# The spreading of expert results in one-pass products of a rounded part and its remainder

## The chip, the cores and the metric

One core of one Trainium2 chip runs one program. The metric is the device time of one execution in microseconds. All data are float32.

## What is computed

One layer of a hybrid model over 128 context tokens and 256 latent tokens (384 tokens, 1024 channels): a normed and modulated input projection, two groups of heads as forward and backward scans, an output projection, and then a mixture of experts in which each token takes 2 of the 8 experts of one of 4 groups. Only this last part bears on the change:

```python
comb = one_hot(ids) weighted by gate                 # (tokens, 32)
for grp in range(N_EXPERT_GROUPS):
    a = einsum('td,edf->tef', t, w_gate[sl])
    u = einsum('td,edf->tef', t, w_up[sl])
    act = silu(a) * u * comb[:, sl, None]
    out = out + einsum('tef,efd->td', act, w_down[sl])
```

An expert has three float32 matrices of 2 MB each (w_gate and w_up 1024x512, w_down 512x1024); all 32 experts are read, 192 MiB in all.

## The kernel before, in words

Everything up to the routing is as long as the experts' part, and the change does not touch it. In the input projection (L641) each weight and each input is held as a rounded part of type fp32r and its remainder, and three one-pass products replace one float32 product; the columns per instruction are 392.

The experts go in 16 pairs (`expert_pair` on TensorE, ScalarE and VectorE, a hardware loop over 15 and the last pair written out). Each expert has 64 slots, so a pair fills the 128 partitions. Of the order of the work in a pair:

- GpSimd gathers the rows of the tokens in the pair's 128 slots from memory (L571), TensorE turns them (L1004), VectorE and ScalarE copy them to SBUF (L1761, L1320). This is done for the next pair in the middle of the present one.
- TensorE makes the gate and then the up products (L1014), each expert of the pair in one half of the columns of the array. When the gate products are done VectorE writes the matrix `sel_t` (L1767): row i, column t is 1 where slot i holds token t.
- ScalarE's SiLU (L1324) and VectorE's product (L1770) give the activation, TensorE turns it (L1021), ScalarE copies it (L1328).
- TensorE makes the down products into two PSUM banks, 5 and 6 (L1029). VectorE copies bank 5 (L1774), ScalarE copies bank 6 (L1330), both into `e_y`, 128x1024, and each adds 1 to `y_half`.
- The spreading: TensorE waits for both halves and multiplies `sel_t` (128x384, the stationary side, 128 columns at a time) by `e_y` (512 columns at a time): six float32 products into the two PSUM banks 7 and 4 in turn (L1038). In the profile a float32 product is two instructions. VectorE adds each to the token sums `y_acc` (L1779). A product waits until the one two before it has been added (`acc_added`).
- Then come the gate products of the next pair.

SyncE loads the weights (`expert_load`, L475). There are six slots of 2 MB, one for each matrix of a pair, and a slot is loaded for the next pair as soon as the products that read it are done (`gate_mm`, `up_mm`, `down_mm`): gate and up of two experts, then down of two (tiles `ring_a`, `ring_b`, and `mix` and `kv` for the down matrices). Every partition reads 16 KB in one run. The first pair's weights are loaded before the loop.

After the loop VectorE scales the sums, adds the residual (L1811, L1812) and norms the rows, and they are stored.

Of the kernel before, what the change touches and what calls it, by code (L numbers as in the profile page):

```python
# [5 lines left out]
P = 128  # L6
D_MODEL = 1024
KD = D_MODEL // P
SEQ, DEC_SEQ = 128, 256
TOK = SEQ + DEC_SEQ  # L10
# [49 lines left out]
def hybrid_step(nc, x_t, xs_t, pos_t, params, masks, w_ada, w_in, w_out, h0_ssd, s0_dn, router, final_rows, w_gate, w_up, w_down,  # L60
                h2_dram, outs):
    fp32, fp32r = mybir.dt.float32, mybir.dt.float32r
    ALU = mybir.AluOpType
    ACT = mybir.ActivationFunctionType
    ctx = ExitStack()
    with ctx:
# [47 lines left out]
        def carve(start, *dims):  # L114
            n = 1
            for d in dims:
                n *= d
            v = temp[:, start:start + n]
            if len(dims) == 1:
                return v  # L120
            names = "abcd"[:len(dims)]
            return v.rearrange(f"p ({' '.join(names)}) -> p {' '.join(names)}", **{c: d for c, d in zip(names[1:], dims[1:])})

        ps = ctx.enter_context(nc.psum_tensor("ps", [P, 8, 512], fp32))
# [35 lines left out]
        for n, (a, w) in enumerate(proj_cols):  # L160
            for b in range(w // P):
                i = len(blocks)
# [183 lines left out]
        e_act = carve(5632, F_EXP)  # L346
        xg_by, e_act_by = xg.rearrange("p (i k) -> p k i", k=KD), e_act.rearrange("p (i f) -> p f i", f=FK)
        e_act_t = carve(6144, FK, P)
        e_y = carve(6656, D_MODEL)
        sel_t = carve(7680, TOK)  # L350
        iota_w = carve(8192, TOK)
        y_acc = carve(0, TT, D_MODEL)
        x2_sq = carve(4096, D_MODEL)
# [46 lines left out]
        y_half = sem("y_half")  # L400
        spread_mm = sem("spread_mm")
# [186 lines left out]
        def _(pe):  # L588
# [26 lines left out]
            for k in range(KD):  # L615
                last = nc.tensor.matmul(ps[:, 1, 0:TOK], mask("ones"), v_t[:, k, :], start=(k == 0), stop=(k == KD - 1))
# [13 lines left out]
            for n, (load, c, kind, i) in enumerate(blocks):  # L630
# [6 lines left out]
                for k in range(KD):  # L637
                    if n == 0:
                        pe.wait_ge(h1_ready, k + 1)
                    for x, (w, h) in enumerate(((w_hi, h1_hi), (w_lo, h1_hi), (w_hi, h1_lo))):  # L640
                        last = nc.tensor.matmul(ps[:, 2 + n % 3, 0:ROW], w[:, k, :], h[:, k, :],  # L641
                                                start=(k == 0 and x == 0), stop=(k == KD - 1 and x == 2))
                last.then_inc(block_mm, 1)
                if n == 9:
# [3 lines left out]
                    for t in range(TT):  # L648
                        for k in range(KD):
                            at = ROW_SEGS[min(t, 1)][0] + max(t - 1, 0) * P  # L650
                            last = nc.tensor.matmul(ps[:, 5, 64 * t:64 * t + 64], h1_t[:, k, at:at + P],
                                                    w_ab[:, k, :], start=(k == 0), stop=(k == KD - 1))
                    last.then_inc(tok_mm, 1)
                if kind == "z" and i == 3:
# [3 lines left out]
                    for t in range(TT):  # L658
                        for m, a, b, o in (("upper", 0, 16, 0), ("lower", 16, 32, 16), ("upper64", 32, 40, 32), ("lower64", 40, 48, 40),
                                           ("ones", 0, 32, 48), ("ones64", 32, 48, 80), ("first64", 32, 48, 96), ("last64", 32, 48, 112)):  # L660
                            last = nc.tensor.matmul(ps[:, 6, t * P + o:t * P + o + b - a], half_ones[m] if m in half_ones else mask(m), g_log[:, t, a:b], start=True, stop=True)
# [95 lines left out]
            for t in range(TT):  # L757
# [4 lines left out]
                for i, src in enumerate((k_t, v_t)):  # L762
                    for b in range(KD):
                        last = nc.tensor.transpose(ps[:, 2 * i + b // 4, (b % 4) * P:(b % 4 + 1) * P], src[:, b, t * P:(t + 1) * P], mask("ident"))
# [122 lines left out]
            for n in range(13):  # L887
# [3 lines left out]
                elif n == 4:  # L891

                    pe.wait_ge(sq_ready, 2)
                    for k in range(KD):
                        last = nc.tensor.matmul(ps[:, 6, 0:TOK], mask("ones"), y_sq[:, k, :], start=(k == 0), stop=(k == KD - 1))
# [63 lines left out]
            for n, k in enumerate((0, 4, 1, 5, 2, 6, 3, 7)):  # L959
                pe.wait_ge(h2_ready[k // 4], k % 4 + 1)  # L960
                for t in range(TT):
                    last = nc.tensor.matmul(ps[:, 5 + t, 0:N_ROUTE], h2_t[:, k, t * P:(t + 1) * P], router_sb[:, k, :],
                                            start=(n == 0), stop=(n == KD - 1))
            last.then_inc(lg_mm, 1)

            for t in range(TT):
                if t:
                    pe.wait_ge(h2t_ready, t)
                for b in range(KD):
                    last = nc.tensor.transpose(ps[:, 3 + b // 4, (b % 4) * P:(b % 4 + 1) * P], h2_t[:, b, t * P:(t + 1) * P], mask("ident"))  # L970
# [3 lines left out]
            for t in range(TT + 1):  # L974
                for u in range(min(t + 1, TT)):
                    last = nc.tensor.matmul(ps[:, 7, t * N_EXPERTS:(t + 1) * N_EXPERTS], mask("strict_up" if u == t else "ones"), any_e[:, u, :],
                                            start=(u == 0), stop=(u == min(t, TT - 1)))
            last.then_inc(rank_mm, 1)

            for t in range(TT):  # L980
                if t:
                    pe.wait_ge(x1t_ready, t)
                for b in range(KD):
                    last = nc.tensor.transpose(ps[:, 5 + b // 4, (b % 4) * P:(b % 4 + 1) * P], x1_t[:, b, t * P:(t + 1) * P], mask("ident"))
# [3 lines left out]
            for j in range(NPAIR):  # L988
                for t in range(TT):
                    last = nc.tensor.matmul(ps[:, 0, 8 * j:8 * j + 6], sel[:, t, 2 * j:2 * j + 2, :].rearrange("p e c -> p (e c)"),  # L990
                                            tg[:, t, j, :], start=(t == 0), stop=(t == TT - 1))
# [3 lines left out]
            for i in range(2):  # L995
                for k in range(KD):
                    last = nc.tensor.matmul(ps[:, 2 + 2 * i + k // 4, (k % 4) * P:(k % 4 + 1) * P],
                                            mod[:, 5 * KD + k, i:i + 1].to_broadcast([P, P]), mask("ident"), start=True, stop=True)
# [8 lines left out]
            def expert_pair(i, more):  # L1007
                pe.wait_ge(xgt_ready, i * 2 + 2)
                for n, done_sem in ((0, gate_mm), (1, up_mm)):
                    for e in range(2):  # L1010
                        pe.wait_ge(slot_in[2 * n + e], i * 16 + 16 * (n_loads[2 * n + e] + 1))
                    for k in range(KD):
                        for e in range(2):
                            last = nc.tensor.matmul(ps[64 * e:64 * e + 64, 2 + n, :], xg_t[:, k, 64 * e:64 * e + 64], slots[2 * n + e][:, k, :],  # L1014
                                                    start=(k == 0), stop=(k == KD - 1), tile_position=(0, 64 * e))
                    last.then_inc(done_sem, 1)
                if more:
                    turn_rows(i + 1)
                pe.wait_ge(hact_ready, i + 1)
                for f in range(FK):  # L1020
                    last = nc.tensor.transpose(ps[:, 4, f * P:(f + 1) * P], e_act_by[:, f, :], mask("ident"))  # L1021
                last.then_inc(at_mm, 1)
                pe.wait_ge(at_ready, i + 1)
                for e in range(2):
                    pe.wait_ge(slot_in[4 + e], i * 16 + 16 * (n_loads[4 + e] + 1))
                for n in range(2):
                    for f in range(FK):
                        for e in range(2):
                            last = nc.tensor.matmul(ps[64 * e:64 * e + 64, 5 + n, :], e_act_t[:, f, 64 * e:64 * e + 64],  # L1029
                                                    down[4 + e][:, f, n * 512:(n + 1) * 512], start=(f == 0), stop=(f == FK - 1),  # L1030
                                                    tile_position=(0, 64 * e))
                last.then_inc(down_mm, 1)

                pe.wait_ge(y_half, i * 2 + 2)
                for m in range(2 * TT):
                    t, n = m // 2, m % 2
                    pe.wait_ge(acc_added, i * 6 + m + 1)
                    nc.tensor.matmul(ps[:, (7, 4)[n], :], sel_t[:, t * P:(t + 1) * P], e_y[:, n * 512:(n + 1) * 512],  # L1038
                                     start=True, stop=True).then_inc(spread_mm, 1)

            pe.wait_ge(slots_ready, 1)
            turn_rows(0)
# [6 lines left out]
            with pe.If(more_than_cap(pe)):  # L1049
                with pe.Fori(0, N_EXPERTS) as e:  # L1050
                    for t in range(TT):
# [3 lines left out]
                        for n in range(2):  # L1055
                            for k in range(KD):
                                last = nc.tensor.matmul(ps[:, n, :], h2_t[:, k, t * P:(t + 1) * P], slots[n][:, k, :], start=(k == 0), stop=(k == KD - 1))
                        last.then_inc(rest_up_mm, 1)
                        pe.wait_ge(rest_act, e * TT + t + 1)
                        for f in range(FK):  # L1060
                            last = nc.tensor.transpose(ps[:, 2, f * P:(f + 1) * P], e_act[:, f * P:(f + 1) * P], mask("ident"))
# [5 lines left out]
                        for n in range(2):  # L1067
                            for f in range(FK):
                                last = nc.tensor.matmul(ps[:, 3 + n, :], e_act_t[:, f, :], down[2][:, f, n * 512:(n + 1) * 512],
                                                        start=(f == 0), stop=(f == FK - 1))  # L1070
# [3 lines left out]
        def _(act):  # L1074
# [247 lines left out]
            def expert_pair(i, more):  # L1322
                act.wait_ge(gate_mm, i + 1)
                nc.scalar.activation(e_silu, ps[:, 2, :], ACT.Silu).then_inc(silu_done, 1)  # L1324
                if more:
                    turned_half(i + 1)
                act.wait_ge(at_mm, i + 1)
                nc.scalar.copy(e_act_t, ps[:, 4, :].rearrange("p (f i) -> p f i", f=FK)).then_inc(at_ready, 1)  # L1328
                act.wait_ge(down_mm, i + 1)
                nc.scalar.copy(e_y[:, 512:1024], ps[:, 6, :]).then_inc(y_half, 1)  # L1330

            turned_half(0)
            with act.Fori(0, NPAIR - 1) as i:
# [16 lines left out]
        def _(dve):  # L1350
# [412 lines left out]
            def expert_pair(i, more):  # L1763
                tok = slot_info[:, bass.ds(i, 1), 0] if more else slot_info[:, i, 0:1]
                gate = slot_gate[:, bass.ds(i, 1)] if more else slot_gate[:, i:i + 1]
                dve.wait_ge(gate_mm, i + 1)
                V.tensor_scalar(sel_t, iota_w, tok, None, ALU.is_equal)  # L1767
                dve.wait_ge(up_mm, i + 1)
                dve.wait_ge(silu_done, i + 1)
                V.scalar_tensor_tensor(e_act, e_silu, gate, ps[:, 3, :], ALU.mult, ALU.mult).then_inc(hact_ready, 1)  # L1770
                if more:
                    turned_half(i + 1)
                dve.wait_ge(down_mm, i + 1)
                V.tensor_copy(e_y[:, 0:512], ps[:, 5, :]).then_inc(y_half, 1)  # L1774
                for m in range(2 * TT):
                    t, n = m // 2, m % 2
                    dve.wait_ge(spread_mm, i * 6 + m + 1)
                    a = y_acc[:, t, n * 512:(n + 1) * 512]
                    V.tensor_tensor(a, a, ps[:, (7, 4)[n], :], ALU.add).then_inc(acc_added, 1)  # L1779
# [131 lines left out]
```

## Time and profile before

| | us |
|---|---|
| median of 3 runs (lowest, highest) | 1254.94 (1251.42, 1256.76) |
| profiled execution, its own time | 1252.61 |
| its span, first to last instruction | 1250.8 |
| PE busy | 1121.9 |
| DVE busy | 519.6 |
| ACT busy | 310.7 |
| mean granted TensorE clock, share of 2.4 GHz | 0.948 |

PE is the matmul side of TensorE, PEld its loading of stationary operands, DVE is VectorE, ACT is ScalarE, POOL is GpSimd, SP is SyncE. Times in rows count from the start of the span. Where a row names a tile, `temp` is a large buffer in which most of the tiles above are cut out, and `ps` is PSUM. "Idle before" names what ended the wait. A granted clock of 1.00 is 2.4 GHz, 0.50 is 1.2 GHz.

### The profile page before, as it was taken

The page shows a single profiled execution, that of the slowest core. Times are in us where ns is not written, and L with a number is a line of the kernel's source. Part 1 is how long each engine was busy: PE and PEld are TensorE (multiplying, and loading weights), DVE is VectorE, ACT ScalarE, POOL GpSimd, SP SyncE. Part 2 cuts the span into 40 slices and gives each one's busy share as a digit, 9 for nine tenths or more (in the row PEclk, how much of TensorE's full clock was granted, in tenths as well). Part 3 has the DMA queues.
Part 4 walks back from the last instruction along what each step waited for, and adds up shares of the span by engine and source line. Part 5 has one row for each costly group of instructions (what it writes and reads, how often), then busy time and mean ns, then how long its engine had stood idle before and what let it go on. Part 6 is the DMA issues. An engine that isn't in the chain of part 4 may idle for free.

```text
span 1250.8 us, 21189 instructions
## 1 busy us (share of the span) xinstructions
PE 1121.9 (90%) x8981; PEld 729.3 (58%) x8981; DVE 519.6 (42%) x1018; ACT 310.7 (25%) x656; POOL 221.2 (18%) x179
## 2 busy tenths in 40 slices
PE   3599999998698899999999789999999999999994
PEld 1499999997455689999655583333333333333331
DVE  1776775334984366666400433222222222222225
ACT  2333334346121324454200221111111111111102
POOL 0354555341121222222000101000000000000000
PEclk9799999898896999999999659999999999999997
DMA  9631333124033410000400729999999999999991
GB/s 360 212 135 68 135 135 135 68 105 190 9 150 125 171 69 4 32 8 4 152 0 1 323 89 388 430 428 428 428 428 427 428 428 428 428 428 427 428 416 52
DMA packets 47851, 284.44 MB, mean 227 GB/s; under 512 B 4736, under 2 KB 12160, under 8 KB 32416
## 3 DMA queue, kind: packets, MB, share of 16 engines
q1 hardware_dynamic: 44528, 271.66, 53.5%
q0 software_dynamic: 3248, 11.68, 2.4%
q8 instruction: 59, 0.97, 0.3%
q14 instruction: 16, 0.13, 0.0%
HBM read 278.61 MB, written 4.72 MB: 227 GB/s over the span
## 4 chain that ended last, share of the span: by engine, by line
PE 77%; DVE 10%; DMA 9%; ACT 2%; issue 2%; SPq 0%; DVEq 0%; POOL 0%; POOLq 0%; ACTq 0%
PE ps L641 17%; PE ps L1014 13%; PE ps L1029 9%; DMA kv<-in_w_down 7%; PE ps L882 7%; PE ps L1038 6%; PE ps L808 3%; PE ps L820 2%; PE ps L817 2%; PE ps L598 2%; DVE temp L1499 1%; DVE temp L1480 1%; PE ps L711 1%; PE ps L1004 1%; PE ps L867 1%
## 5 line engine op out<-in xcount | busy, mean ns | idle before, releaser
L641 PE MATMUL ps<-h_hi,w_split 128*128 128x392 f32 x800 | 214.4, 349 | 12.4 <-DVE h_lo L1388 12.4
L641 PEld LDWEIGHTS ps<-h_hi,w_split 128*128 128x128 f32 x800 | 148.5, 190 | 16.7 <-issue 13.2
L641 PE MATMUL ps<-h_lo,w_split 128*128 128x392 f32 x400 | 137.3, 343 | 0.0
L514 POOL TENSOR_TENSOR w_split<-ring_a,w_split 128x1024 fp32r<-128x1024 f32 x46 | 110.8, 2410 | 107.3 <-ACT w_split L1107 107.3
L1029 PE MATMUL ps<-mix,temp 128*64 128x512 f32 x256 | 113.2, 595 | 13.6 <-ACT temp L1328 10.0
L1014 PE MATMUL ps<-ring_a,temp 128*64 128x512 f32 x512 | 113.4, 595 | 1.0 <-DVE temp L1761 1.0
L1029 PE MATMUL ps<-kv,temp 128*64 128x512 f32 x256 | 113.3, 595 | 0.0
L1014 PE MATMUL ps<-ring_b,temp 128*64 128x512 f32 x512 | 112.8, 592 | 0.6 <-DMA ring_b<-in_w_up 0.6
L1038 PE MATMUL ps<-temp 128*128 128x512 f32 x192 | 92.6, 618 | 13.8 <-DVE temp L1774 13.8
L1398 DVE SCALAR_TENSOR_TENSOR temp<-ps,pc,temp 128x388 f32<-128x388 f32 x136 | 84.6, 622 | 4.8
L1779 DVE TENSOR_TENSOR temp<-temp,ps 128x512 f32<-128x512 f32 x96 | 66.0, 687 | 40.3 <-PE ps L1038 40.3
L1107 ACT CAST w_split<-ring_a 128x1024 fp32r<-128x1024 f32 x46 | 48.3, 1049 | 132.4 <-PE ps L641 132.4
L1014 PEld LDWEIGHTS ps<-ring_b,temp 128*64 128x64 f32 x512 | 38.3, 137 | 72.8 <-issue 72.8
L1029 PEld LDWEIGHTS ps<-mix,temp 128*64 128x64 f32 x256 | 33.7, 137 | 79.7 <-issue 72.5
L1014 PEld LDWEIGHTS ps<-ring_a,temp 128*64 128x64 f32 x512 | 35.8, 137 | 76.1 <-issue 76.1
L641 PEld LDWEIGHTS ps<-h_lo,w_split 128*128 128x128 f32 x400 | 75.9, 190 | 0.0
L1038 PEld LDWEIGHTS ps<-temp 128*128 128x128 f32 x192 | 29.9, 188 | 77.4 <-DVE temp L1779 41.9
L548 POOL TENSOR_TENSOR temp<-bc,masks_sb 128x256 f32<-128x256 f32 x60 | 45.7, 778 | 118.7 <-DVE bc L1549 71.6
L1774 DVE COPY temp<-ps 128x512 f32<-128x512 f32 x16 | 11.1, 692 | 126.8 <-PE ps L1029 126.8
L571 POOL DMA_INDIRECT temp<-h_rows,cur_tok x16 | 18.6, 1160 | 254.9 <-PE ps L1004 254.6
L1564 DVE TENSOR_TENSOR temp<-temp,ps 128x512 f32<-128x512 f32 (+1 forms) x60 | 38.1, 634 | 53.7 <-PE ps L820 53.4
L1324 ACT ACTIVATE temp<-ps 128x512 f32<-128x512 f32 x16 | 9.6, 598 | 184.4 <-PE ps L1014 184.4
(279 smaller groups left out, 1582.8 us busy)
## 6 DMA issues: line engine op xcount, KB each, us to landing
ring_a<-in_w_gate SPq DMA_DIRECT2D x32, 2048.0 KB, 14.5
ring_b<-in_w_up SPq DMA_DIRECT2D x32, 2048.0 KB, 18.5
kv<-in_w_down SPq DMA_DIRECT2D x16, 2048.0 KB, 21.4
mix<-in_w_down SPq DMA_DIRECT2D x16, 2048.0 KB, 16.5
ring_a<-in_w_in SPq DMA_DIRECT2D x11, 2048.0 KB, 7.7
ring_a<-in_w_ada SPq DMA_DIRECT2D x6, 2048.0 KB, 10.1
ring_b<-in_w_ada SPq DMA_DIRECT2D x6, 2048.0 KB, 18.4
ring_a<-in_w_out SPq DMA_DIRECT2D x2, 2048.0 KB, 14.3
```

Source lines behind the costliest of these rows:

```text
L514: nc.gpsimd.tensor_tensor(w_split[:, n % 4, 1, :, :], slots[slot_of[load]][:, :, c:c + P], w_split[:, n % 4, 0, :, :].bitcast(fp32), ALU.s ...
L548: nc.gpsimd.tensor_tensor(dn_off[a][lev % 2], dn_m[a], mask(f"lev{par}_{LEVELS[lev]}").unsqueeze(1).to_broadcast([P, 4, DN_CHUNK]), ALU.mu ...
L641: last = nc.tensor.matmul(ps[:, 2 + n % 3, 0:ROW], w[:, k, :], h[:, k, :], start=(k == 0 and x == 0), stop=(k == KD - 1 and x == 2))
L808: last = nc.tensor.matmul(A[rows, h, :], off[rows, h, :], mask("eye")[rows, :] if lev == 0 else d[rows, h, :], start=True, stop=True, tile ...
L882: last = nc.tensor.matmul(ps[:, 4 + b % 4, 0:TOK], slots[slot_of[load]][:, k % KD, (b % 4) * P:(b % 4 + 1) * P], mix[:, k, :], start=(k == ...
L1014: last = nc.tensor.matmul(ps[64 * e:64 * e + 64, 2 + n, :], xg_t[:, k, 64 * e:64 * e + 64], slots[2 * n + e][:, k, :], start=(k == 0), sto ...
L1029: last = nc.tensor.matmul(ps[64 * e:64 * e + 64, 5 + n, :], e_act_t[:, f, 64 * e:64 * e + 64], down[4 + e][:, f, n * 512:(n + 1) * 512], s ...
L1038: nc.tensor.matmul(ps[:, (7, 4)[n], :], sel_t[:, t * P:(t + 1) * P], e_y[:, n * 512:(n + 1) * 512], start=True, stop=True).then_inc(spread ...
L1107: nc.scalar.copy(w_split[:, n % 4, 0, :, :], slots[slot_of[load]][:, :, c:c + P]).then_inc(hi_ready, 1)
L1398: ins = V.scalar_tensor_tensor(c_acc, row[:, j:j + W5], col("conv_w", CONV_W * i + j), c_acc, ALU.mult, ALU.add)
L1564: V.tensor_tensor(dn_dd[a][g][:, at:512], dn_dd[a][g][:, at:512], ps[:, a, at:512], ALU.subtract).then_inc(d_ready[a], 1)
L1779: V.tensor_tensor(a, a, ps[:, (7, 4)[n], :], ALU.add).then_inc(acc_added, 1)
```

## The change

The results of the down products are no longer held as float32 but as a rounded part `e_hi` of type fp32r (written by the same two copies) and the remainder `e_lo`, also fp32r, which VectorE makes by subtracting the rounded part from the two PSUM banks, in one instruction over 1024 columns. TensorE waits for all three and makes each of the six products as two fp32r products that add up in PSUM. `sel_t` becomes fp32r as well, as 0 and 1 are exact in it. The new tiles lie in the buffer of the slot table `sel`, which is no longer read in the loop, and `sel_t` where a part of `e_y` was. The weights of the experts are loaded as before.

```diff
-        e_y = carve(6656, D_MODEL)
-        sel_t = carve(7680, TOK)
+        sel_flat = sel[:, :, :, :].rearrange("p t e c -> p (t e c)")
+        e_hi, e_lo = sel_flat[:, 4096:4096 + D_MODEL], sel_flat[:, 4096 + D_MODEL:4096 + 2 * D_MODEL]
+        sel_t = h1_lo[:, :, :].rearrange("p k t -> p (k t)")[:, 2624:2624 + TOK]
...
-                pe.wait_ge(y_half, i * 2 + 2)
+                pe.wait_ge(y_half, i * 3 + 3)
                 for m in range(2 * TT):
                     t, n = m // 2, m % 2
                     pe.wait_ge(acc_added, i * 6 + m + 1)
-                    nc.tensor.matmul(ps[:, (7, 4)[n], :], sel_t[:, t * P:(t + 1) * P], e_y[:, n * 512:(n + 1) * 512],
-                                     start=True, stop=True).then_inc(spread_mm, 1)
+                    for part, e_part in enumerate((e_hi, e_lo)):
+                        last = nc.tensor.matmul(ps[:, (7, 4)[n], :], sel_t[:, t * P:(t + 1) * P], e_part[:, n * 512:(n + 1) * 512],
+                                                start=(part == 0), stop=(part == 1))
+                    last.then_inc(spread_mm, 1)
...
-                nc.scalar.copy(e_y[:, 512:1024], ps[:, 6, :]).then_inc(y_half, 1)
+                nc.scalar.copy(e_hi[:, 512:1024], ps[:, 6, :]).then_inc(y_half, 1)
...
-                V.tensor_copy(e_y[:, 0:512], ps[:, 5, :]).then_inc(y_half, 1)
+                V.tensor_copy(e_hi[:, 0:512], ps[:, 5, :]).then_inc(y_half, 1)
+                dve.wait_ge(y_half, i * 3 + 2)
+                V.tensor_tensor(e_lo, ps[:, 5:7, :].rearrange("p n d -> p (n d)"), e_hi.bitcast(fp32), ALU.subtract).then_inc(y_half, 1)
```

## Rows read from the trace of the kernel before

**Rows 1.** The page: busy time of the engines, DMA share in 40 slices.

```profile
PE 1121.9 (90%) x8981; PEld 729.3 (58%) x8981; DVE 519.6 (42%) x1018; ACT 310.7 (25%) x656; POOL 221.2 (18%) x179
...
DMA  9631333124033410000400729999999999999991
```

**Rows 2.** Window of the loop: length; PE, PEld, DVE, ACT, POOL busy; clock; DMA share, GB/s.

```profile
758.30:1220.80 462.50, 435.04 (x1836) 156.56 (x1832) 101.21 (x152) 53.74 (x76) 16.04 (x28) 1.00 1.00 424
```

**Rows 3.** The chain of waits, early and middle pairs: start, length, what.

```profile
767.48 7.11 PE ps L1029 x32
...
948.62 7.11 PE ps L1029 x32
...
956.57 5.79 PE ps L1038 x12
962.37 13.88 PE ps L1014 x64
...
978.80 7.11 PE ps L1029 x32
```

**Rows 4.** The chain of waits, late pairs.

```profile
1137.75 23.06 DMA kv<-in_w_down
...
1160.85 7.11 PE ps L1029 x32
...
1191.49 7.11 PE ps L1029 x32
...
1221.39 7.11 PE ps L1029 x32
```

**Rows 5.** SyncE's timeline: the last load's issue.

```profile
1199.05 0.38 SPq L475 DMA_DIRECT2D kv<-in_w_down  x1
```

**Rows 6.** DMA issues from 1198.5 us on: KB, us from issue to landing.

```profile
kv<-in_w_down SPq DMA_DIRECT2D x1, 2048.0 KB, 21.7
```

**Rows 7.** Timeline of one spreading, from the copy to the next gate products.

```profile
1198.62 0.69 DVE L1774 COPY temp<-ps 128x512 f32<-128x512 f32 x1 [7.93 <-PE ps L1029]
...
1199.45 5.79 PE L1038 MATMUL ps<-temp 128*128 128x512 f32 x12 [0.87 <-DVE temp L1774]
...
1200.61 0.69 DVE L1779 TENSOR_TENSOR temp<-temp,ps 128x512 f32<-128x512 f32 x1 [1.29 <-PE ps L1038]
1201.35 0.30 PEld L1038 LDWEIGHTS ps<-temp 128*128 128x128 f32 x2 [0.75 <-DVE temp L1779]
...
1204.11 0.30 PEld L1038 LDWEIGHTS ps<-temp 128*128 128x128 f32 x2 [0.56 <-DVE temp L1779]
...
1205.17 0.20 PEld L1014 LDWEIGHTS ps<-ring_a,temp 128*64 128x64 f32 x4 [0.76 <-issue]
```

**Rows 8.** Groups of VectorE after the loop: busy us, mean ns.

```profile
L1812 DVE TENSOR_TENSOR temp<-temp,x_ssd 128x1024 f32<-128x1024 f32 x3 | 3.7, 1225 | 0.1
```

**Rows 9.** PE's timeline in the input projection, one-pass products.

```profile
149.84 0.52 PE L641 MATMUL ps<-h_hi,w_split 128*128 128x392 f32 x2
...
150.37 0.52 PE L641 MATMUL ps<-h_hi,w_split 128*128 128x392 f32 x2
```

**Rows 10.** Timeline of the last spreading: its copy and its last add.

```profile
1228.53 0.69 DVE L1774 COPY temp<-ps 128x512 f32<-128x512 f32 x1 [8.61 <-PE ps L1029]
...
1235.11 0.69 DVE L1779 TENSOR_TENSOR temp<-temp,ps 128x512 f32<-128x512 f32 x1 [0.17 <-PE ps L1038]
```

**Rows 11.** Windows of 3.4 us, columns as in rows 2.

```profile
302.10:305.50 3.40, 1.95 (x17) 1.76 (x16) 3.12 (x9) 3.40 (x1) 0.00 (x0) 1.00 0.00 0
305.50:308.90 3.40, 2.72 (x22) 2.59 (x23) 3.40 (x11) 3.07 (x4) 0.01 (x1) 1.00 0.00 0
985.90:989.30 3.40, 2.54 (x6) 0.97 (x6) 1.91 (x3) 1.87 (x2) 0.19 (x1) 1.00 1.03 434
1234.00:1237.40 3.40, 1.07 (x3) 0.24 (x2) 2.52 (x3) 0.00 (x0) 0.00 (x0) 1.00 0.02 5
1237.40:1240.80 3.40, 0.00 (x0) 0.00 (x0) 3.33 (x4) 1.65 (x4) 0.00 (x0) 0.50 0.00 0
```

## The prediction

> **What bounds the kernel now.** I read the page first, to see which stage is large and what is busy in it; then the windows over the expert loop; then the chain of waits through the loop and its end; then the landings, and last the timeline of one spreading. The page shows TensorE busy for 90% of the span, and DMA engines that are full from two thirds of it onward [rows 1]. That last third is the loop over 16 pairs of experts, and only this loop is touched. From 758.3 to 1220.8 us the DMA share is 1.00 at 424 GB/s, while PE is busy for 435 of 462.5 us at the full clock [rows 2]. So two limits lie almost on each other, and the question is which one has room.
>
> **TensorE's limit**: in the early and middle pairs the chain is PE and what PE waits for, one piece after another: down products 7.11, a copy, spreading 5.79, gate and up 13.88, turning and the rest, and the down products start again after 978.80 - 948.62 = 30.18 us [rows 3]. No DMA is in it. **The DMA's limit**: in the late pairs the chain changes to the landing of the second down matrix, and the down products start at 1160.85 and 1191.49, that is 30.64 us apart [rows 4]. The loads run 0.46 us per pair slower than PE, but they had a lead from the start; it is used up at about the twelfth pair. From the first down products (767.48) to the last (1221.39) are 453.91 us, 15 pairs of 30.26. PE alone would have taken 15 x 30.18 = 452.7, up to 1220.2. The last matrix is issued at 1199.05 [rows 5] and lands 21.7 us later [rows 6], at 1220.8, so DMA alone allows a start at about 1220.8. The queue has been full since 758.3, before the first spreading, and never ran dry: a 2 MB load would need 5 us at 424 GB/s and takes over 20 to land, so other loads stand before it all the time. The landing at 1220.8 is therefore set by bytes. **A faster PE cannot bring the last down products before 1220.8: at most 0.6 us can be won in the loop. A slower PE has no cover: whatever it loses per pair counts almost 15 times.**
>
> **The change, part by part.** I take the spreading of the pair that ends its down products at 1198.60 (the copy starts at 1198.62) [rows 7].
>
> *Now*: copy of one half by DVE 0.69, the other on ScalarE beside it; the first product starts at 1199.45, 0.83 after the copy's start. The first add starts at 1200.61, so a product of two instructions takes 1.16 to its add. The add takes 0.69 and frees the bank; the third product starts at 1201.35, 1.90 after the first. Third to fifth is the same 1.90, the sixth starts at 1204.11, and the next pair's gate products at 1205.17, 1.06 after it, which is two instructions of 0.43 and 0.20 to change over. From the end of the down products to the next gate products: 6.57 us.
>
> *Added*: a subtraction on DVE over 1024 columns, with PSUM and the rounded part as inputs, and PE waits for it. The trace has no such form. The nearest rows are the adds of 128x1024 at the end, mean 1.23 us [rows 8], and the 512-column add from PSUM, 0.69 [rows 7]; two of the latter would be 1.38, and one of them is the least it can be. I take 1.22 (bounds 0.69 and 1.38), with 0.02 for its wait. It stands wholly on PE's path. The Trainium skill (VectorE: DVE Perf Modes, "The TRN2 errata") gives (N+151)/0.96 for a float32 add of two tensors: an estimate of 1.22 us here and a sum that is the same. Behind the subtraction on DVE's queue wait only the six adds, which need the products anyway; DVE's rounding copy and ScalarE's both end before its wait matters. ScalarE's table load comes behind its half as before. No DMA is added or moved, and the places of the buffers change nothing in the order: the new ones are free since the slot table was built. The rounding of the 0/1 matrix costs at most some tenths on a DVE that is idle for over 6 us there, so nothing; its cover would have to shrink below one instruction.
>
> *Changed*: each of the six products is still two instructions of 512 columns, but one-pass ones. The projections use the same type: three such instructions of 392 columns every 0.53 us (149.84 to 150.37), 0.178 each [rows 9], against 0.43 for 512 columns in four-pass form. Scaled by columns that is at most 0.23 for 512, at least 0.178; I take 0.22. A product then occupies PE for 0.43 instead of 0.86, and its add can start after 1.16 - 0.43 = 0.74. The cycle through one bank becomes 0.74 + 0.69 + 0.05 = 1.48 instead of 1.90. But the two banks share one DVE, and its adds (2 x 0.69 and two gaps) need 1.42: the loop is now set by product, add and wait in turn, not by PE.
>
> *Sum*: after the down products: copy done 0.71, remainder done 1.95, first product 2.05, fifth 2.05 + 2 x 1.48 = 5.01, sixth held by the fourth add, 5.76, then 0.43 and 0.20: the gate products start at 6.39, against 6.57. **Each pair's PE path gets 0.2 us shorter** (bounds: 0.7 shorter with the cheapest subtraction; 0.2 longer with the dearest, 0.23 per instruction and 0.1 more of latency). PE's own period becomes 30.0. The lead of the loads is used up some pairs earlier, and the rest waits for DMA: the wait on the second down matrix is what is late next. Last down products: 1221.39 - 0.2 = 1221.2, above the floor of 1220.8. At the end, copy to last add is now 1235.11 + 0.69 - 1228.53 = 7.27 us [rows 10]; new it is 2.03 + 5.06 = 7.1. Together -0.4 us on the profiled execution: 1252.61 becomes 1252.2. The median shown is 2.3 above this execution, so 1254.94 becomes **1254.5**.
>
> **Rivals.**
>
> *The clock falls in the spreading (slower).* After the down products PE now rests 2.05 us, not 0.83, and then works only 0.43 of every 0.7. In the 3.4 us behind the down products it was busy for 2.54 and stayed at 2.4 GHz; in the same stretch of the new kernel it would be about 1.2. The trace has 1.07 busy, after which the clock was at 1.2 GHz, and 1.95, after which it stayed [rows 11]. So 1.2 lies near the side that fell. The Trainium skill (TensorE: Matmul & The Clock Gate, "HAM oscillation") says that kernels whose PE idles between groups fall to the half clock again and again; no pair of the old loop shows it. A fall there would make the remaining products as slow as they are now: 2 x 0.42 in the cycles and 0.43 in the last product, some 1.3 us. It decides from the point where PE's mean period exceeds (1220.8 - 767.5) / 15 = 30.22, that is with a fall in one pair of six. Which pairs are hit depends on where the spreading lies when the chip judges; I think of a part of them, not all. Half of the pairs: 30.0 + 0.65 = 30.65 and +6.5 in the loop, if all 15 pairs took part; a third of them +3. All of them: 31.3 and +16, so 1271. I put this case at 1257 with a range of 1254 to 1264, chance 0.30, and all pairs at 0.04.
>
> *One-pass instructions of 512 columns with a 128-column 0/1 matrix are no faster (slower; the change doesn't do what it says).* Then the spreading stays at 5.79 and the 1.24 of the subtraction is simply added: 15 x 1.24 - 0.6 = +18 in the loop and +1.2 at the end, 1274. Against it stand 1200 instructions of the projections at 0.178. Chance 0.05.
>
> *The loads give way (faster).* If the queue were not full but only slowed by PE's late releases, a shorter PE path would bring every load forward: 15 x 0.2 = 3 us, or 10 with the cheapest subtraction, 1244 to 1252. Against it stands the DMA share of 1.00 over the whole loop and the fixed 30.64 between landings. Chance 0.04.
>
> **How the numbers follow.** The forecast has 0.57: the loads set the loop and a few tenths move. Clock in part of the pairs 0.30, in all 0.04, no gain of the one-pass form 0.05, faster loads 0.04. About 0.5% (6.3 us) is what a measurement of this kernel can tell from no change; three runs of before spread over 5.3 us. Slower by more than that needs 0.4 us per pair beyond the floor: the two dear cases (0.09) and the upper third of the clock case, less a little, 0.07: 0.16. Faster by over 0.5% would need 1248.7, which only the cheapest subtraction without a DMA floor reaches: 0.03. The same: 0.81. The range, 1251 to 1262, takes in the forecast with the scatter of runs and most of the clock case, and leaves out the dear cases and the faster ones.
>
> **What the new profile would show.** Right: two-instruction products 0.43 apart; a 128x1024 subtraction of about 1.2 us on DVE in each pair; 6.4 us from the last down product to the next gate product; the chain on the second down matrix already from about the ninth pair, landing at 1220.8 again, DMA share 1.00. The clock row of the loop tells the first rival: below 1.00 it is at work, and the waits on the down loads vanish from the chain. If the products lie 0.86 apart the second is right. If the last landing comes before 1219, my floor is wrong, and with it the claim that nothing can be won here.

## The result

The changed kernel takes 1260.11 us (median of 9 runs, 1258.14 to 1265.09), the kernel before beside it 1254.79 (9 runs, 1251.21 to 1256.76): ratio 1.0059, 95% interval 1.0043 to 1.0076. It is slower: the medians differ by 5.3 us, the means, from which the ratio is taken, by 7.4, and the interval lies wholly above 1. The forecast was 1254.5 and no change. The range, 1251 to 1262, holds the time, but only because it took in most of the case of the first rival, and it went that rival's way.

The profiled execution, the longest of the nine, has a span of 1263.3 us against 1250.8. First the page, the rows that answer to [rows 1] with the granted clock beside them:

```profile
PE 1112.5 (88%) x8981; PEld 747.0 (59%) x8981; DVE 537.2 (43%) x1034; ACT 310.1 (25%) x656; POOL 221.2 (18%) x179
...
PEclk9799999898886999999999669989999999999997
DMA  9532333134041510100400929999999999999981
```

The tenths of the clock row hide it: one 8 among the nines of the loop. The windows over the loop show it (columns as in [rows 2]; the first row is the whole loop, the others are spreadings of single pairs, from the first product to the next gate products):

```profile
771.30:1233.20 461.90, 412.78 (x1792) 165.58 (x1792) 115.92 (x164) 52.67 (x73) 15.11 (x27) 0.96 0.99 417
...
904.90:910.20 5.30, 5.17 (x12) 2.72 (x13) 3.30 (x5) 0.00 (x0) 0.18 (x1) 0.68 1.01 429
...
935.90:940.30 4.40, 3.87 (x14) 1.95 (x16) 3.14 (x5) 0.00 (x0) 0.18 (x1) 1.00 1.02 434
...
1058.80:1063.10 4.30, 3.78 (x13) 1.88 (x14) 3.06 (x5) 0.00 (x0) 0.18 (x1) 1.00 1.02 432
...
1119.70:1125.00 5.30, 5.18 (x12) 2.55 (x12) 3.44 (x5) 0.00 (x0) 0.18 (x1) 0.68 1.01 427
```

The loop had a clock of 1.00 before [rows 2] and has 0.96 now. It is not this execution alone: over the whole span the mean granted clock is 0.927 to 0.933 in all 14 executions of the changed kernel, and 0.942 to 0.950 in those of the kernel before that ran beside the experiments. Spreadings with the same instructions come in two kinds: at 1.00 they take 4.3 to 4.4 us, at 0.68 they take 5.3. A mean of 0.68 over 5.3 us is 3.4 us at 1.2 GHz and the rest at 2.4. In 12 of the 16 pairs the clock falls 2 to 3.7 us after the end of the down products. The chain of waits shows what that does to a pair (start, length, what):

```profile
1018.61 7.11 PE ps L1030 x32
...
1026.47 1.24 DVE sel L1779
...
1049.60 7.11 PE ps L1030 x32
...
1079.63 7.11 PE ps L1030 x32
...
1110.52 7.11 PE ps L1030 x32
```

A pair without a fall is 1079.63 - 1049.60 = 30.03 us, 0.15 shorter than the 30.18 of [rows 3]; a pair with one is 30.99 or 30.89. All pairs at 30.03 would be 450.4 us from the first to the last down products; it was 1233.22 - 771.29 = 461.9. So the falls cost 11.5 us in the loop, the change itself gave back 2.3 against 15 x 30.18, and the waits for the loads, 1.2 in the kernel before, are gone: +8.0 against the 453.9 of before. Of the 11 falls between the first and the last down products, nine cost 0.85 to 1.02 each; one, where the clock stayed low for twice as long and into the gate products, cost 2.4. The eleventh, in the last of these pairs, shows as 0.6 only (30.66 us), because that pair is shorter by itself: before it is 29.90, not 30.18. Of the remaining 4.5 us of the two spans, 3.8 lie ahead of the loop, in a part that the change does not touch and that differs by as much between executions (the loop began at 767.3 to 771.3 in the runs below); 0.7 lie at the end, where the last spreading has a fall too. A second profiled execution of the changed kernel, at 1260.38 us nearer the median, has 460.3 us from the first to the last down products: 9.9 for falls, and +6.4 against 453.9.

No down products of the changed kernel wait for a load any more: the last matrix was issued at 1210.12, landed 17.7 us later at 1227.8, and PE used it at 1233.2. That landing is late because the slot came free late; 453.3 us behind the first down products, the distance of before, would have been 1224.6, so the floor of the loads lies over 8 us under PE in this execution.

One spreading without a fall in the timeline:

```profile
1056.73 0.69 DVE L1777 CAST sel<-ps 128x512 fp32r<-128x512 f32 x1 [7.86 <-PE ps L1030]
...
1057.46 1.23 DVE L1779 TENSOR_TENSOR sel<-ps,sel 128x1024 fp32r<-128x1024 f32 x1
...
1058.81 1.19 PE L1040 MATMUL ps<-sel,h_lo 128*128 128x512 f32 x4 [2.13 <-DVE sel L1779]
1059.58 1.28 DVE L1784 TENSOR_TENSOR temp<-temp,ps 128x512 f32<-128x512 f32 x2 [0.90 <-PE ps L1040]
...
1060.32 0.30 PEld L1040 LDWEIGHTS ps<-sel,h_lo 128*128 128x128 f32 x2 [0.75 <-DVE temp L1784]
...
1063.08 0.21 PEld L1015 LDWEIGHTS ps<-ring_a,temp 128*64 128x64 f32 x4 [0.36 <-issue]
```

Against [rows 7]: the subtraction took 1.23, the first product started 2.08 us after the copy's start instead of 0.83, its add 0.77 later instead of 1.16, the third product 1.51 after the first instead of 1.90, and the next gate products 6.35 after the copy's start instead of 6.55.

### The profile page after: what moved, and what is told of

Its sections match the earlier page's. It is cut to its first block, busy times and chain, and to the rows that moved or that the text cites. A ratio compares the mean times of both kernels' runs of the same rounds, so it can differ in the third digit from the quotient of the medians.

```text
span 1263.3 us, 21235 instructions
## 1 busy us (share of the span) xinstructions
PE 1112.5 (88%) x8981; PEld 747.0 (59%) x8981; DVE 537.2 (43%) x1034; ACT 310.1 (25%) x656; POOL 221.2 (18%) x179
## 4 chain that ended last, share of the span: by engine, by line
PE 81%; DVE 11%; ACT 3%; DMA 2%; issue 2%; SPq 1%; DVEq 0%; ACTq 0%
PE ps L1015 18%; PE ps L642 17%; PE ps L1030 9%; PE ps L883 7%; PE ps L1040 5%; PE ps L809 3%; PE ps L818 2%; PE ps L821 2%; DMA ring_b<-in_w_ada 2%; DVE sel L1779 2%; PE ps L599 1%; PE ps L712 1%; PE ps L1005 1%; PE ps L732 1%; DVE temp L1784 1%
## 5 line engine op out<-in xcount | busy, mean ns | idle before, releaser
L1040 PE MATMUL ps<-sel,h_lo 128*128 128x512 f32 x192 | 77.4, 537 | 37.8 <-DVE sel L1779 33.9
L1040 PEld LDWEIGHTS ps<-sel,h_lo 128*128 128x128 f32 x192 | 39.3, 243 | 82.6 <-issue 45.0
L1015 PEld LDWEIGHTS ps<-ring_a,temp 128*64 128x64 f32 x512 | 38.4, 138 | 70.2 <-issue 70.2
L1777 DVE CAST sel<-ps 128x512 fp32r<-128x512 f32 x16 | 11.1, 692 | 126.6 <-PE ps L1030 126.6
```

What stands on the lines that cost most here:

```text
L1040: last = nc.tensor.matmul(ps[:, (7, 4)[n], :], sel_t[:, t * P:(t + 1) * P], e_part[:, n * 512:(n + 1) * 512], start=(part == 0), stop=(par ...
```

## The experiments

The theory: the falls of the clock are the whole loss, and they come because PE does too little around the spreading. Rivals: the wait for the remainder costs something else; it is the length of PE's rest, not the amount of its work, that brings the falls; the loads give way.

### PE kept busy in the wait

```diff
+                for _ in range(2):
+                    nc.tensor.matmul(ps[:, 2, :], mask("ident"), e_act_t.rearrange("p f i -> p (f i)"), start=True, stop=True)
                 pe.wait_ge(y_half, i * 3 + 3)
```

> The changed kernel with two idle float32 products (about 1.7 us of PE work, their result is not used) put ahead of the wait for the remainder, where PE rests 2 us; the rest of the path stays as it is. If the fall of the granted clock is what costs the time, the clock row of the loop is 1.00 in every slice, the pairs go at 30.0 us of PE's own until the loads hold them, the last down products start about 1220.8 plus whatever the start of the loop is later, and the kernel is level with the one before: ratio 0.999 to 1.001. If it is the remainder's wait as such, or the changed operands, the ratio stays at 1.005 to 1.007.

Measured: 1254.45 us, ratio 1.0001 (0.9988 to 1.0014). The window over its loop, and its chain in the late pairs:

```profile
768.00:1221.70 453.70, 427.35 (x1854) 169.24 (x1854) 113.91 (x164) 52.72 (x73) 15.18 (x27) 1.00 1.00 425
```

```profile
1038.76 7.11 PE ps L1030 x32
...
1046.32 23.04 DMA kv<-in_w_down
```

The clock is 1.00 again. Its early pairs go at 30.01 to 30.05 us and the later ones at 30.64, held by the loads from the ninth on, where the kernel before had the twelfth. This is the picture of my forecast, and the only difference from the changed kernel is work of which nobody uses the result. The falls are the loss. This run doesn't tell whether the added work or the shorter rest keeps the clock; the orders of the work below bear on that.

### Half of the filling, and the change itself again

> The changed kernel itself, beside the variants below on the same chip. Ratio 1.004 to 1.007, with the clock at one half in 10 to 15 of the 16 spreadings and each of these pairs about 31.0 us long against 30.0.

> The changed kernel with one idle float32 product (0.86 us of PE work) in the rest ahead of the remainder instead of two. If what counts is how much PE does around the spreading, half of the filling may already be enough: then as with two, clock 1.00 and ratio 0.999 to 1.001. If it is not, falls remain in a part of the pairs and the ratio lies between, 1.001 to 1.004.

The changed kernel again: 1260.81 us, ratio 1.0057 (1.0043 to 1.0071), again 12 falls in 16 pairs of the profiled execution. With one idle product: 1253.85 us, 1.0009 (0.9998 to 1.0019), and no fall in the profiled loop. Half of the filling is enough there. A rare fall in other executions isn't excluded, but many are: the mean granted clock over the whole span is 0.942 to 0.949 in all 11, as in the kernel before.

### The rounded parts first

```diff
+                def spread(m, part):
+                    t, n = m // 2, m % 2
+                    return nc.tensor.matmul(ps[:, (7, 4)[n], :], sel_t[:, t * P:(t + 1) * P], (e_hi, e_lo)[part][:, n * 512:(n + 1) * 512],
+                                            start=(part == 0), stop=(part == 1))
+
+                pe.wait_ge(y_half, i * 3 + 2)
+                for m in range(2):
+                    pe.wait_ge(acc_added, i * 6 + m + 1)
+                    spread(m, 0)
                 pe.wait_ge(y_half, i * 3 + 3)
                 for m in range(2 * TT):
-                    t, n = m // 2, m % 2
-                    pe.wait_ge(acc_added, i * 6 + m + 1)
...
+                    if m >= 2:
+                        pe.wait_ge(acc_added, i * 6 + m + 1)
+                        spread(m, 0)
+                    spread(m, 1).then_inc(spread_mm, 1)
```

> The changed kernel with the rounded parts of the first two products ahead of the wait for the remainder, and their remainder parts behind it. The amount of PE work in the 3.4 us after the down products stays the same (four one-pass instructions, 0.86 us), but PE no longer rests for 2 us in one piece, only 0.83 and 0.8. If the length of the rest decides on the clock, no fall is seen and the ratio is 0.998 to 1.001. If the amount of work decides, the clock still falls in about as many pairs (11 of 16 in the changed kernel), each pair's own period is 0.2 us shorter than there, and the ratio is 1.002 to 1.006.

Measured: 1261.12 us, ratio 1.0052 (1.0036 to 1.0069). Its chain and two spreadings:

```profile
981.66 7.11 PE ps L1030 x32
...
1012.37 7.11 PE ps L1030 x32
...
1043.06 7.08 PE ps L1030 x31
```

```profile
990.80:995.90 5.10, 4.55 (x12) 2.44 (x12) 3.26 (x5) 0.00 (x0) 0.18 (x1) 0.67 0.99 421
...
1021.50:1026.60 5.10, 4.54 (x12) 2.43 (x12) 3.26 (x5) 0.00 (x0) 0.18 (x1) 0.67 1.00 427
```

Cutting the rest of 2 us in two did not help: the length of one unbroken rest is not the cause. (The 11 of 16 in the text above is one short: the changed kernel had 12.) The two pairs without a fall took 29.79 and 29.72 us; then the clock fell in every one of the last 14 pairs, 3.3 to 3.8 us after the end of the down products in each, and those in the loop took 30.7, the last 30.4. A pair shortened by 0.3 fell more often than the unshortened one. The falls and the pairs had come into step. The one profiled execution shows that, not why it held.

### That order with PE kept busy

> The first two rounded parts ahead of the remainder's wait, and one idle float32 product ahead of those, while the halves are copied. The clock theory: no falls, PE's own pair 29.7 to 29.9 us, the loads hold the loop from about the seventh pair on, and the last spreading is 0.2 us shorter: ratio 0.998 to 1.000, the best that this form can give, since the floor of the loads stays. A rival that this order costs something of its own (as in the same order without the idle product, 1.005) would show a ratio above 1.003 at a clock of 1.00.

Measured: 1252.56 us against 1253.52, ratio 0.9987 (0.9978 to 0.9996). This is the only version with the full result that is ahead of the kernel before, by 1 to 2 us. The interval lies just below 1, but the difference is less than the 0.5% that I set for telling a change from none. Clock and loads:

```profile
767.30:1220.50 453.20, 416.02 (x1822) 161.55 (x1822) 113.84 (x164) 52.68 (x73) 15.11 (x27) 1.00 1.00 425
```

```profile
945.86 7.11 PE ps L1030 x32
953.42 23.06 DMA kv<-in_w_down
976.52 7.11 PE ps L1030 x32
```

PE's own pair is 29.71 us, and from the seventh pair on it is 30.65, set by the loads. So this order costs nothing of its own; what it lacked was work.

### The remainder left out

```diff
-                pe.wait_ge(y_half, i * 3 + 3)
+                pe.wait_ge(y_half, i * 2 + 2)
...
-                    for part, e_part in enumerate((e_hi, e_lo)):
+                    for e_part in (e_hi,):
                         last = nc.tensor.matmul(ps[:, (7, 4)[n], :], sel_t[:, t * P:(t + 1) * P], e_part[:, n * 512:(n + 1) * 512],
-                                                start=(part == 0), stop=(part == 1))
+                                                start=True, stop=True)
...
-                dve.wait_ge(y_half, i * 3 + 2)
-                V.tensor_tensor(e_lo, ps[:, 5:7, :].rearrange("p n d -> p (n d)"), e_hi.bitcast(fp32), ALU.subtract).then_inc(y_half, 1)
```

> The changed kernel without the remainder: its subtraction, its wait and its products are left out, so the sums hold the rounded results only. PE rests 0.8 us instead of 2, but works even less. If the amount of work decides on the clock, it falls here too, perhaps in every pair; and since PE's path is some 1.9 us per pair shorter than in the kernel before, the floor of the loads hides it: the last down matrix still lands 453.3 us after the first down products, ratio 0.997 to 0.999. If the rest of 2 us was the cause, the clock stays at 1.00 in the spreadings, at the same ratio. If falls cost time although PE has room, the ratio is above 1.003.

Measured: 1252.71 us, ratio 0.9996 (0.9982 to 1.0010), above my 0.997 to 0.999 in the middle, within it at the edge. The clock falls in 12 of the 15 pairs of the loop, here about at the end of the spreading and on into the gate products:

```profile
1017.70:1021.10 3.40, 1.73 (x4) 0.67 (x4) 2.70 (x5) 1.87 (x2) 0.04 (x1) 1.00 1.00 423
...
1022.40:1025.80 3.40, 3.37 (x8) 1.18 (x10) 0.54 (x1) 0.00 (x0) 0.00 (x0) 0.51 1.00 424
```

PE rests 0.8 us only, works one instruction per product, and the clock falls all the same. But the first row also shows that the words "works even less" don't hold right behind the down products: 1.73 us busy there, against 1.19 to 1.28 in the changed kernel. The falls come later here too, 4.4 to 5.1 us after the down products and not 2 to 3.7, and in the 3.4 us ahead of each the profile has PE busy for 2.3 to 2.5 us. Ahead of the falls of the changed kernel's loop it is 1.2 to 1.4. So one number of busy time doesn't part what falls from what doesn't: 2.3 is above the 1.95 of [rows 11], which no fall followed. Part of this is the measure: the profile gives each of these thin instructions 0.50 us, though four in a row take only 1.19 in the changed kernel. That PE does too little is thus shown by adding work, not by a level of the busy time.

In most of the loop the falls cost nothing here: the chain goes from one landing of the second down matrix to the next, 30.65 us apart, with one down product group between them:

```profile
987.51 23.05 DMA kv<-in_w_down
...
1010.60 7.11 PE ps L1030 x32
...
1018.16 23.06 DMA kv<-in_w_down
...
1041.22 0.04 issue
```

The exception is the end of this execution: the clock fell once more while PE waited for the last load, and the last down products took 8.74 us instead of 7.11. That 1.6 us has no cover, and it is most of what the measured ratio lies above the middle of mine.

### The floor of the loads

The kernel before with two of the six products and adds:

```diff
-                for m in range(2 * TT):
-                    t, n = m // 2, m % 2
-                    pe.wait_ge(acc_added, i * 6 + m + 1)
+                for m in range(2):
+                    t, n = 2, m
+                    pe.wait_ge(acc_added, i * 2 + m + 1)
...
-                for m in range(2 * TT):
-                    t, n = m // 2, m % 2
-                    dve.wait_ge(spread_mm, i * 6 + m + 1)
+                for m in range(2):
+                    t, n = 2, m
+                    dve.wait_ge(spread_mm, i * 2 + m + 1)
```

> The kernel before with only the last two of the six products and adds of each pair (the sums of the first two blocks of tokens are left out). PE's path is 3.8 us per pair shorter. If the loads are a floor set by bytes, the last down matrix lands as before, about 1220.8, each pair takes 30.6 us from the first on with PE waiting for the down matrices, and the whole gains 0.6 us in the loop and 3.8 at the end, some 4 to 5 us, ratio 0.996 to 0.997. If PE's releases set the loads, the loop gains up to 15 x 3.8 = 57 us, ratio 0.95.

Measured: 1250.45 us, ratio 0.9965 (0.9951 to 0.9979). Its first down products start at 771.13, the last matrix is issued at 1202.73 and lands 21.7 us later:

```profile
771.13 7.11 PE ps L1029 x32
```

```profile
kv<-in_w_down SPq DMA_DIRECT2D x1, 2048.0 KB, 21.7
```

From the first down products to the last landing are 453.3 us, the same 453.3 as in the kernel before (1220.8 - 767.5), with 57 us of PE's path taken out. The loads do not give way; the gain is the shorter end. The wait moved to another place than I wrote: PE waits for the up matrices in the middle of a pair, and its chain has them. Its clock falls there: it is 0.95 over the loop, with 13 falls, and the up products behind the wait take 8.8 us, where the gate products ahead of it take 7.1. The loads cover that as well, 30.66 us a pair.

### The wait alone, on float32 products

```diff
+        e_lo = sel[:, :, :, :].rearrange("p t e c -> p (t e c)")[:, 4096 + D_MODEL:4096 + 2 * D_MODEL]
...
-                pe.wait_ge(y_half, i * 2 + 2)
+                pe.wait_ge(y_half, i * 3 + 3)
...
+                dve.wait_ge(y_half, i * 3 + 2)
+                V.tensor_tensor(e_lo, ps[:, 5:7, :].rearrange("p n d -> p (n d)"), e_y, ALU.subtract).then_inc(y_half, 1)
```

> The kernel before with the subtraction added and waited for by PE, while the six products stay float32 ones on the unrounded result (the remainder made is not used). The theory that PE has no cover: each pair's path grows by 1.24 to 1.26 us, the period is 31.4 us, the last down products start at about 1239, and with 1.25 at the end the kernel is 18 to 20 us slower, ratio 1.014 to 1.016, with the clock at 1.00. The rival that the loads hide it (they take 30.64 per pair late in the loop): 15 x 0.8 or less, ratio below 1.010. If the clock falls here too, more than 1.016.

Measured: 1284.06 us, ratio 1.0235 (1.0213 to 1.0258), more than I had worked out. Two of its spreadings, 14 instructions in each row, the first at the full clock, the second with a fall:

```profile
844.70:850.50 5.80, 5.80 (x14) 1.94 (x16) 3.44 (x5) 0.00 (x0) 0.18 (x1) 1.00 1.02 435
876.10:883.50 7.40, 7.36 (x14) 2.65 (x16) 3.47 (x6) 0.00 (x0) 0.18 (x1) 0.77 1.00 426
```

The clock fell in 6 of the 15 pairs of the loop, although these products are float32 ones with two instructions of 0.43 us each, and each fall cost 1.51 us (pairs of 31.45 and 32.96 us). 15 x 31.45 + 6 x 1.51 is 480.8, and the loop took 480.6. So the longer rest alone, in front of the old products, is enough for some falls: in the 3.4 us ahead of them PE was busy for 1.3, as little as in the changed kernel. To separate the two costs:

> The kernel before with the subtraction waited for by PE (its result not used), and two idle float32 products in that wait. Without them this was 1.0235, with 6 falls of about 1.5 us in the 15 pairs of the loop that the profile shows. If the falls are all that stands between this and the working with no cover (15 x 1.26 - 0.6 in the loop, 1.25 at the end), the clock is 1.00, every pair takes 31.45 us, and the kernel is 19 to 20 us slower than before, ratio 1.015 to 1.016. If the subtraction's wait costs in some other way, it stays above 1.020.

Measured: 1273.70 us, ratio 1.0144 (1.0117 to 1.0172). Its loop:

```profile
768.00:1241.00 473.00, 455.78 (x1859) 162.78 (x1857) 118.63 (x166) 53.67 (x75) 15.81 (x27) 1.00 0.98 409
```

No falls, and the pairs take 31.45 us (the last 31.16, where it was 29.90): the wait by itself costs 1.27 us in each of the 15 pairs, in full. The difference of the means, 18 us, lies just below the 19 to 20 of my working, which the interval holds. The pairs are as long as those without a fall in the kernel without the idle products, so these cost nothing.

## Why the prediction was wrong

**The bounds of the loop were right.** PE at 30.18 and the loads at 30.64 per pair [rows 3, 4], the floor set by bytes at 453.3 us behind the first down products, and no cover for a slower PE: the cut to two products and the float32 kernel with the filled wait show the one and the other, the first to 0.1 us, the second within 2 us.

**The terms of the sum were right.** The subtraction 1.23 us (1.22 said), product to add 0.77 (0.74), the cycle of a bank 1.51 (1.48), one-pass instructions 0.23 apart (0.22; four in a row take 1.19, of which the last is shown with 0.50), the end of the down products to the next gate products 0.02 + 6.35 = 6.37 (6.39), PE's pair 30.03 (30.0). One slip changes nothing: the last of the 15 pairs is 29.90 long for PE, so PE alone would have taken 452.4, not 452.7. With PE kept busy, the time is that of the kernel before, ratio 1.0001, as forecast. The rival of a one-pass product that is not faster is out: 0.77 to the add, not 1.16. The rival of loads that give way is out by the cut kernel.

**The step that failed is that the forecast's sum has no term for falls of the clock in the spreading.** It put them at nothing and left them to a rival, 0.57 against 0.30 (and 0.04). The runs show 11 falls in the 15 pairs, nine of them at 0.94 us in the mean, 11.5 us in all and +8.0 in the loop net (9.9 and +6.4 in the second profiled execution). With the falls gone, the ratio is 1.0001. I had rows that pointed to it [rows 11]: 1.07 us busy in 3.4 was followed by a fall, 1.95 was not, and the changed spreading would have about 1.2. The trace of the kernel before has a nearer case still, which those rows leave out, with 1.20 busy and the clock at one half right behind it:

```profile
291.90:295.30 3.40, 1.20 (x9) 0.96 (x9) 0.56 (x1) 2.11 (x6) 2.23 (x7) 1.00 1.01 429
295.30:298.70 3.40, 3.04 (x14) 2.49 (x15) 0.00 (x0) 1.13 (x4) 1.55 (x8) 0.50 1.02 425
```

On the other side it has 1.56 busy from 748.0 us on, with the clock at 1.00 behind it.

The stretch behind the down products in two pairs of the changed kernel, the first without a fall, the second with one (the clock goes down near its end):

```profile
1056.70:1060.10 3.40, 1.19 (x4) 0.67 (x4) 2.44 (x3) 1.87 (x2) 0.17 (x1) 1.00 1.00 423
...
1117.60:1121.00 3.40, 1.28 (x5) 0.96 (x4) 2.12 (x3) 1.87 (x2) 0.07 (x1) 0.85 1.02 428
```

That is 1.19 and 1.28: the number was right. I wrote that it "lies near the side that fell" and then gave the larger chance to the other side, since no pair of the old loop had a fall; but the old loop had 2.54 there, and so said nothing about 1.2. Such a number doesn't decide for the single pair either, as the 1.19 without a fall shows; what sets the four pairs without one apart is not shown. The Trainium skill (TensorE: Matmul & The Clock Gate, "HAM oscillation") describes a PE that idles between its groups and falls again and again, in an example with waits of about 3 to 5 us for a transfer. This kernel fell again and again too, in 12 of 16 pairs, but with rests of 2.1 us, and with one of 0.8 in the kernel without the remainder: here shorter rests were enough than in that example.

**Inside the rival**, two sizes were off and in part cancelled. A fall costs 0.94 us in the mean of nine pairs, not 1.3. I had taken every product after the second as slowed; by the windows the clock is down for 3.4 us of the 5.3, so a part of them. That this is the whole reason is argued, not shown. On the other hand falls came in three quarters of the pairs, not in a third to a half. Together they give 11.5 us of falls and +8.0 in the loop of the profiled execution; I had written +6.5 for half of the pairs. The 1257 put on this case is 3 us short; its range, 1254 to 1264, holds the 1260.1.

**What I had missed in working out the cost**: I priced the falls one by one and did not ask what one does to the next pair. In the order with the rounded parts first they came in 14 pairs in a row. That a fall changes the length of its pair, and so where the next pair stands, would explain it, but no run here tests it.

## What to carry to other kernels

A faster form of products can lose by being faster: where the matmuls of a stretch are made thinner or are held back by a wait, add up how busy TensorE stays there and compare it with stretches of the same trace that did and did not precede a fall of the granted clock. Take this as a warning, not as a limit, since the busy time ahead of falls went from 1.2 to 2.5 us in 3.4 between the forms here. The test is cheap: idle products in a wait that exists anyway cost nothing here and kept the clock. And before speeding up an engine, compare its period with that of the loads: here 3.8 us less of PE work per pair was worth 4 us in all, at the end and not in the loop.

## What was not expected of the hardware

- The same instructions in the same loop are in one pair followed by a fall and in the next not; the number is 12 of 16 in two executions of the changed kernel, 14 of 16, all in a row and in one execution, in the order with the rounded parts first, and 6 of the loop's 15 in the float32 kernel with the longer wait.
- An amount of idle work of 0.86 us per pair moved the clock from 0.96 to 1.00 over the loop. The granted clock in tenths of 40 slices shows nearly nothing of it; the windows over single spreadings show it at once.
- Falls are nearly free where the loads hold the loop (12 of 15 pairs with the remainder left out, ratio 0.9996; 13 falls with two products, ratio 0.9965) and dear where PE does (0.94 us each on one-pass products, 1.51 on float32 ones, and 1.6 on the last down products with the remainder left out).
